# Moving the key evictions of one branch ahead of a modulation slab in a hybrid diffusion trunk

## The diff under test

The eviction of the four key products of branch a moves from behind the gate arithmetic to a place behind two of the three modulation slabs that stood ahead of it. The slabs are now 2 ahead of the keys and 3 between the keys and the gate arithmetic (before: 3 ahead of the gate arithmetic, 2 among the keys). The first modulation slab has a semaphore of its own, so its sum can start before the second slab has landed; two counts elsewhere are adapted to that. ACT runs a square root on one column ahead of the wait for the sum of squares.

```diff
-MODS_WITH_K, MODS_WITH_V = (0, 0, 2, 0), (2, 1, 0, 0)
+MODS_WITH_V = (2, 1, 0, 0)
...
-            return S(f"q_in{i % 7}"), 32 if i == 7 else (16, 48, 80)[i]
+            return S(f"q_in{i % 7}"), 48 if i == 7 else (32, 48, 80)[i]
...
             act.wait_ge(S("ld_vec"), 32)
+            link(A(rstd[:, 0:1], C('epsD'), ACT.Sqrt))
             got('ss1')
...
             def early_sums(j):
-                dve.wait_ge(pair_in(j), 32)
+                if j:
+                    dve.wait_ge(pair_in(j), 32)
+                else:
+                    dve.wait_ge(S("q_in0"), 16)
                 mod_slab(early_w[2 * j], 8 + 2 * j)
+                if j == 0:
+                    dve.wait_ge(pair_in(j), 16)
                 mod_slab(early_w[2 * j + 1], 2 * j)
...
+            mod(2)
+
+            bk, bv = a_bias[:, 0, :], a_bias[:, 1, :]
+            dve.wait_ge(S("ld_a"), 16 * 6)
+            link(TSC(bk, bk, P ** -0.5, None, ALU.mult))
+            for n in range(NT):
+                got(('a_k', n))
+                STT(out=a_k[:, n, :], in0=bank(('a_k', n)), scalar=P ** -0.5, in1=bk, op0=ALU.mult, op1=ALU.add)\
+                    .then_inc(free_sem(('a_k', n)), 1)
+
             mod(3)
-
             dve.wait_ge(S("a_ln"), 1)
-            dve.wait_ge(S("ld_a"), 16 * 6)
...
-
-            bk, bv = a_bias[:, 0, :], a_bias[:, 1, :]
-            link(TSC(bk, bk, P ** -0.5, None, ALU.mult))
-            for n in range(NT):
-                got(('a_k', n))
-                STT(out=a_k[:, n, :], in0=bank(('a_k', n)), scalar=P ** -0.5, in1=bk, op0=ALU.mult, op1=ALU.add)\
-                    .then_inc(free_sem(('a_k', n)), 1)
-                mod(MODS_WITH_K[n])
...
-            dve.wait_ge(S("mods01_then_own_x"), 64)
+            dve.wait_ge(S("mods01_then_own_x"), 48)
...
-                sp.dma_start(early_w[2 * j], mods_in[2 * j]).then_inc(pair_in(j), 16)
+                sp.dma_start(early_w[2 * j], mods_in[2 * j]).then_inc(pair_in(j) if j else S("q_in0"), 16)
```

## The program it belongs to

```python
mod = (jax.nn.silu(cond) @ lp['w_mod'] + lp['b_mod'])[:, None, :]
sh1, sc1, g1, sh2, sc2, g2 = jnp.split(mod, 6, axis=-1)
h = rmsnorm(x, lp['norm1_g']) * (1.0 + sc1) + sh1
p = split_columns(h @ lp['w_in'] + lp['b_in'])
ka = p['a_k'].reshape(bsz, t, H_A, DH_A) * DH_A ** -0.5
va = p['a_v'].reshape(bsz, t, H_A, DH_A)
li = p['a_i'].reshape(bsz, t, 2, H_A)
lf = jax.nn.log_sigmoid(p['a_f'].reshape(bsz, t, 2, H_A))
# mlstm_scan: b = cumsum(lf); weights exp(b_t - b_s + li_s - m_t) with a running maximum m
```

## The kernel as it stood

| what | before |
|---|---|
| timed runs, median (range) | 862.46 us (843.68 to 902.99) |
| profiled execution | 842.96 us |
| span of its slowest core (core 3) | 841.1 us |
| PE, DVE, ACT, POOL busy in that span | 727.8, 444.3, 255.2, 221.7 us |
| first wait of DVE for modulation slabs, ending at 21.06 us | 5.92 us |
| table load of ACT ahead of the square root, at 21.18 us | 1.28 us |
| reciprocal of the norm on DVE | starts at 25.64 us |
| first projection matmul of PE | 31.61 us |
| idle time of PE ahead of the fourth value product, cores 3, 0, 7, 4 | 12.57, 10.86, 7.49, 6.34 us |
| share of DMA busy, 60 to 96 us; 96 to 110 us | 0.99; 0.44 |

### Profiler output for the unedited kernel

How to read it: one execution, slowest core, us unless ns; L and a number is a source line. 1 busy time by engine, 2 the same in 40 slices (tenths; PEclk the granted TensorE clock), 3 DMA queues, 4 the chain that set the end, 5 groups by cost and what they waited for, 6 DMA issues and landing times.

```text
span 841.1 us, 10136 instructions; the slowest of 8 cores (824.7 to 841.1 us)
## 1 busy us (share of the span) xinstructions
PE 727.8 (87%) x3798; PEld 527.8 (63%) x3798; DVE 444.3 (53%) x967; ACT 255.2 (30%) x558; POOL 221.7 (26%) x224
## 2 busy tenths in 40 slices
PE   6599679999999999999988999997897897666654
PEld 2479578898996988856878989996332252111111
DVE  3842597572242532427649273259799843443344
ACT  4214011126214110244375412222344422232223
POOL 0020021603721321104136200031356524233300
PEclk9699979799999999899999979999999979999998
DMA  8999858560537221403424777959999999999994
GB/s 252 348 294 302 288 141 297 191 253 7 201 133 226 101 100 42 159 24 140 160 96 167 246 273 223 331 173 329 342 348 335 341 337 341 325 346 341 333 332 165
DMA packets 29733, 197.34 MB, mean 235 GB/s; under 512 B 3822, under 2 KB 4207, under 8 KB 7028
## 3 DMA queue, kind: packets, MB, share of 16 engines
q0 software_dynamic: 16640, 113.91, 40.4%
q1 hardware_dynamic: 12100, 81.70, 28.2%
q10 hardware_dynamic: 944, 1.08, 0.4%
HBM read 194.90 MB, written 1.01 MB: 233 GB/s over the span
## 4 chain that ended last, share of the span: by engine, by line
PE 48%; DMA 23%; DVE 15%; issue 4%; ACT 4%; POOL 2%; SPq 1%; another core or an unknown queue 1%; DVEq 0%; POOLq 0%; ACTq 0%
DMA mem<-uv_in,mem 16%; PE ps L542 15%; PE ps L556 9%; DMA mem<-mods_in 7%; PE ps L896 3%; DVE mem L1928 3%; PE ps L598 3%; PE ps L812 2%; DVE mem L1438 2%; PE ps L931 2%; PE ps L860 2%; PE ps L1056 2%; PE ps L841 1%; DVE mem L1952 1%
## 5 line engine op out<-in xcount | busy, mean ns | idle before, releaser
L1056 PE MATMUL ps<-mem 128*86 128x512 f32 x344 | 171.5, 632 | 62.8 <-ACT mem L1393 62.4
L1056 PEld LDWEIGHTS ps<-mem 128*86 128x86 f32 x344 | 50.1, 161 | 180.4 <-ACT mem L1393 114.9
L542 PE MATMUL ps<-mem 128*128 128x256 f32 x640 | 149.0, 394 | 12.6 <-DVE mem L1548 12.6
L1928 DVE SCALAR_TENSOR_TENSOR mem<-mem 128x1024 f32<-128x1024 f32 x86 | 105.3, 1226 | 90.8 <-DMA mem<-uv_in,mem 89.9
L542 PEld LDWEIGHTS ps<-mem 128*128 128x128 f32 x640 | 125.4, 198 | 31.4 <-DVE mem L1548 13.0
L2270 POOL DMA_INDIRECT mem<-uv_in,mem x86 | 97.9, 1138 | 149.1 <-DVE mem L1928 71.7
L556 PE MATMUL ps<-mem 128*128 128x128 f32 x896 | 110.4, 282 | 0.0
L556 PEld LDWEIGHTS ps<-mem 128*128 128x128 f32 x896 | 105.5, 196 | 1.7 <-issue 0.6
L1438 DVE SCALAR_TENSOR_TENSOR mem<-mem 128x1024 f32<-128x1024 f32 x48 | 57.1, 1239 | 26.5 <-DMA mem<-mods_in 26.4
L1390 ACT ACTIVATE mem<-mem 128x1 f32<-128x1 f32 x86 | 17.4, 203 | 161.5 <-DVE mem L1928 161.3
L2225 POOL TENSOR_TENSOR mem<-mem 128x192 f32<-128x192 f32 (+5 forms) x28 | 24.8, 887 | 60.1 <-PE ps L841 38.7
(11 more groups left out here) (398 smaller groups left out, 964.7 us busy)
## 6 DMA issues: line engine op xcount, KB each, us to landing
mem<-slabs_in SPq DMA_DIRECT2D x58, 1024.0 KB, 7.3
mem<-mods_in POOLq DMA_DIRECT2D x16, 1024.0 KB, 8.6
mem<-mods_in SPq DMA_DIRECT2D x10, 1024.0 KB, 22.9
mem<-bf_in SPq DMA_DIRECT2D x4, 1024.0 KB, 18.1
mem<-x_in SPq DMA_DIRECT2D x4, 512.0 KB, 8.1
mem<-uv_in,mem POOLq DMA_INDIRECT x86, 25.1
mem<-cst_in SPq DMA_DIRECT2D x1, 1323.0 KB, 23.7
mem<-lruw_in POOLq DMA_DIRECT2D x1, 1024.0 KB, 5.1
```

The lines of the kernel that those rows point to most:

```text
L542: mm = mm_(bank(key)[:, i * 256:(i + 1) * 256], hT[:, k, n * P:(n + 1) * P], w[:, k, :], start=(k == 0), stop=(k == KD - 1))
L1056: mm = mm_(ps[0:OWN, a, :], actz[:, i % NZ, :], uv_ring[i % GR][:, D + a * 512:D + (a + 1) * 512], start=(i == 0), stop=(i == OWN - 1))
L1928: STT(out=prod[:, i % 2, :], in0=uv_ring[i % GR][:, 0:D], scalar=1.0, in1=h2x[phase(i)], op0=ALU.mult, op1=ALU.mult, accum_out=dots[:, i:i ...
```

## Timing with the edit

Faster: a run takes 0.59% less time than it did.

| what | before | after |
|---|---|---|
| timed runs, median (range), 7 each | 860.38 us (841.44 to 902.99) | 837.75 us (831.9 to 855.64) |
| profiled execution | 842.96 us | 834.09 us |
| span of its slowest core | 841.1 us (core 3) | 832.3 us (core 1) |
| idle time of PE ahead of the fourth value product, 8 cores | 5.42 to 12.57 us | none |
| idle time of PE ahead of the key transposes, 8 cores | none | 0 to 4.98 us |

The ratio of after to before is 0.9941, with a 95% interval of 0.9915 to 0.9966: 0.6% faster, about 5 us.

A forecast was written before the change was run, and what follows sets the result against it. PE's stall for a PSUM bank and its clock loss were the bound: 15.6 us removed, some 3 us of new wait, net 12; from 842.96 and 862.46 that gives 831 to 850, forecast 846 us, range 829 to 859.

The forecast's parts named there:

- What bounded it: PE's 12.57 us stall at branch a's fourth value product plus 3.1 us at lower clock; 15.6 us go.
- The new wait: At the key transposes, PE reaches them at 125, waits some 3 us for the query eviction's bank, at about 128.
- I expect the gain to reach the end: Behind the transposes PE heads the chain of waits to 255 us, slabs load in step, so the gain lasts.
- The slowest core gains 10 to 12 us: Net 12 us on the profiled core; others stall 6.3 to 10.9 us, so the slowest gains about 10 to 12.
- Part comes back: Gate arithmetic follows two more slabs of 2.3 us each, starting about 104 instead of 95; PE then waits some 3 us.
- The start: Table load of 1.28 us hidden and first slab summed earlier: about 2 us, ending in the wait at the transposes.
- The strongest way to the other side: Slab 12 takes 37.1 us, gate arithmetic ends near 129, transposes and later work fall some 5 us later: 867 us.
- the argument in microseconds: For the whole kernel, 12 us less than the profiled 842.96 and the timed median 862.46 gives 831 to 850 us.
- the likeliest class: Total time within 2% of before, chance 0.72; faster by over 2% had 0.22, slower by over 2% 0.06.

The follow-up runs named there:

- the kernel without waits: Changed kernel with branch a's query eviction before the third modulation slab and branch b's first two evictions before the reciprocal of the bounds; ratio to before 0.9910.
- the second session: Changed kernel run once more beside the kernel before, the same pair on another chip; ratio to before 0.9934 (0.9910 to 0.9958).

## Review

### Why the prediction was right in the first half and wrong in the second

**What bounded it: right.** PE stood 12.57 us on core 3 for a PSUM bank whose eviction stood behind a modulation slab and 13 us of gate arithmetic. With the evictions ahead, all cores run the value products without a gap (27.90 us for four on core 3). The load they wait for had landed by 83.8 us, where 86 was forecast, and the stall and its clock loss (a granted clock of 0.71 in the 10 us behind it) are gone.

**The new wait: right.** The gate arithmetic was forecast to start at 104 and started at 103.8; the query eviction was forecast for 128 and came at 126.5; PE was to wait some 3 us for it ahead of the transposes of branch a's own keys and waited 4.98, as the 2 us that the start brings end in the same wait. The net at these transposes was to be 12 us on core 3 and was 13.2. The 104 was not fully accounted for: the two slabs named for it are 4.6 us of the 9, and the trace shows DVE waiting 3.55 and 2.88 us for the landing of just these slabs.

**"I expect the gain to reach the end": wrong, and this is the main cause of the small outcome.** Of 10.1 us gained at the key transposes, on the mean of the cores, 6.7 are left some 35 us later at the scores, the first attention product of branch a; from there on the mean of the cores keeps it (7.6 at the last expert matmul). The prediction charged the new wait with its own length only, though it had just counted 3.1 us of clock loss behind the old one. PE stands idle for up to 4.98 us ahead of the key transposes, comes out at half clock (0.50 from 127 to 133 us), and the way from there to the scores took 40.4 us instead of 35.0 on core 3, 36.6 instead of 33.2 on the mean of the cores. Filling that wait with useless matmuls brought the way back to 32.8 us, and evicting early what PE waits for to 33.2. With the waits gone the mean of the cores ended 10.7 us below the kernel before, instead of 6.2. Thin matmuls on the same way lower the clock too, with no wait at all (0.52 on one core of the kernel without waits), and six of 20 cores that waited over 4 us took only 34.4 to 34.7 us: the idle wait adds to a loss that is there already, and does so often, not always. The Trainium skill, in "TensorE: Matmul & The Clock Gate", section "What's actually happening", says that a gate passes only part of the clock's pulses, by how busy the engine has lately been; the granted clock of 0.50 behind the idle wait, against 0.79 behind the filled one on core 5, agrees.

**The slowest core gains 10 to 12 us: wrong.** The prediction looked at the core that stalled longest, and had the others' stalls at 6.3 to 10.9 us, where the trace has 5.42 to 12.22. The time is that of the slowest core, and another took its place: core 1 had stalled 8.41 us, started its transposes 6.5 us earlier and its scores 1.0 us earlier, and ended the slowest at 832.3 us, 2.7 us below its own 835.0. Core 3 went from 841.1 to 831.2 us. On the mean of the timed runs of the second session the slowest core went from 844.9 to 839.2 us and the mean of the cores from 837.5 to 831.2. What a kernel gains on the mean of its cores is not what it gains in the time: the keys alone gave 3.5 and 0.5 us, the kernel without waits 10.7 and 7.4.

**The gate arithmetic behind two more slabs, of which the prediction said "Part comes back": wrong in sign.** It was booked as a cost of some 9 us of lateness. With it put back behind the third slab, and the keys left ahead, the ratio to before was 0.9997 (0.9973 to 1.0021) instead of 0.9941. The sums that now stand ahead of it free the slab buffers early: on core 2 the seventh load behind the first eight is issued at 94.7 us, and at 109.8 us in that run, where DVE then waited 8.8 us for it. So the keys alone do not give the result. The later gate arithmetic without the earlier keys was not run.

**The start: the 2 us were there and ended where forecast.** The first projection starts 1.9 us earlier on the mean, and with the old start put back the transposes were 0.4 us later. Whether the time feels it is open: the old start gave a ratio of 0.9967 against 0.9934, with intervals that overlap; on the means of the timed runs it was 3.3 us slower on the slowest core and 1.2 over all cores.

**The strongest way to the other side** did not come: the modulation slab that might have taken 37 us, and held the gate arithmetic to 129, was issued at 73.6 on core 3 and its sum began at 101.5, so it took at most 28.

**The number.** 846 us lay between 831, from the profiled execution, and 850, from a median of three widely scattered runs. The forecast of 846 against 862.46 says 1.9%, the argument in microseconds said 1.4%, and 0.6% was measured. The range held the median of 837.75 us and the likeliest class, within 2%, was the one that came.

### What to carry to other kernels

When a stall of TensorE is removed, follow the engine to its next wait and charge that with the clock behind it as well: here, on the four cores that stood idle for 4.5 to 5.0 us, the work behind took 39.3 us on the mean instead of 34.2. Work that looks like mere lateness on the vector engine may be what frees a buffer and starts the next load; see what each step releases before it is put behind others. And take the gain from the core that will be slowest afterwards, not from the one that stalled longest.

### What the runs showed of the hardware that was not expected

A vector instruction of 128x8 elements took 4.33 us where it began 0.2 us behind a GpSimd tensor_tensor on 128x2048, and 0.16 us on another core where it began ahead of it (both in the kernel where the query's and two of branch b's evictions come early, so that PE has no wait up to the scores). The GpSimd instruction took 4.51 us, and the vector instruction ended 4.53 us behind its start. The Trainium skill, in "SBUF — State Buffer", section "Who interferes with whom", says that a DVE instruction with two inputs in SBUF, as this one has, contends with a GpSimd instruction that reads SBUF, for a port pair that is an exclusive lock. The traces agree. Over the seven traces of the changed kernel and its variants the same vector instruction began 0.03 to 4.18 us behind the start of that GpSimd instruction on 23 cores, and ended 4.53 to 4.55 us behind it on every one. On 13 cores it began before it and took 0.16 or 0.17 us.

What hung on it was larger: PE stood 2.30 us ahead of the numerators of branch a on that core (core 5), and it then worked at a granted clock of 0.50 from 223 to 235 us, where core 3 had 1.00; the way to branch b took 12 us more. Over the same seven traces eight cores waited 1.32 to 2.48 us there and took 91.9 to 94.7 us for a way that the others took in 82.2 to 84.3. The eight are those whose vector instruction began 0.03 to 1.20 us behind the GpSimd instruction. None of them was in the two executions of the changed kernel itself. In four of the five traces that had such cores, one of them was the slowest core. So the times of those kernels hold this loss beside what was meant to be tested.
